# Routing stage of a two-block transformer kernel: six places for the copied scores, thirty early expert tiles

## The chip, the cores and the metric

The kernel runs on one core of a Trainium2 chip. The time is the device time of one execution in microseconds (us). Three runs of the kernel before gave 4100.52, 4090.88 and 4092.3 us; their median is 4092.3 us.

## What is computed

The program applies a two-layer transformer block and then a second block to 512 tokens of 1024 numbers, all in float32. The change lies in the last part of the second block, a layer of product-key experts (PEER). In the reference it reads:

```python
q = (xb @ w_pq).reshape(PEER_BLOCK, PEER_HEADS, 2, PEER_DKH)      # 8 heads, 2 halves of 128
s = jnp.einsum('thpd,hpkd->thpk', q, sub_keys)                     # 128 scores per half
sv, si = lax.top_k(s, PEER_TOPK)                                   # 16 best of each half
cand = (sv[:, :, 0, :, None] + sv[:, :, 1, None, :])...            # sums of the two halves
best, pos = lax.top_k(cand, PEER_TOPK)                             # 16 experts per head
g = jax.nn.softmax(best, axis=-1)
act = jax.nn.gelu(jnp.einsum('thkd,td->thk', expert_u[eidx], xb))
return jnp.einsum('thk,thkd->td', (g * act), expert_v[eidx])
```

There are 128 x 128 experts, each with a row of `expert_u` and a row of `expert_v`. Each token uses 8 x 16 = 128 of them.

## The kernel before, in words

The kernel is a sequence of stages with a barrier between them; in a stage each engine has its own list of instructions, written out by hand, and the engines wait for one another on semaphores. The order in each list is fixed. The second block ends with three stages. Three of the four blocks of 128 tokens (384 tokens, `DENSE`) go through the experts densely: the 16384 experts are cut into 128 tiles (`NT`) of 128 experts, and every tile is applied to all 384 tokens with a weight that is zero for experts not chosen. The fourth block gathers its own rows of `expert_u` and `expert_v` by indirect DMA. Products are made from a high and a low part of each operand (`HI`, `LO`; three passes, `PASSES`), so each tile of weights that arrives is cast to its high part by ScalarE and its low part is made by a subtraction elsewhere.

Each of the 128 tiles needs an "up" product (tile of `expert_u` times the tokens, 24 matmuls), a GELU, a scaling by the expert weights, and a "down" product (18 matmuls) that adds to a sum in PSUM. The up product and the GELU don't depend on the routing. So some tiles, listed in `EARLY` (line 2707) and spread evenly over the 128, get theirs ahead: the first `EARLY_ROUTE` = 24 of the list in the routing stage, the next `EARLY_SPREAD` = 12 in the spread stage. Their 384-wide results are written to DRAM (`early_acts`) and read back in the experts stage. The other tiles are `PLAIN`. A tile t is in the list where (t+1) x 36 // 128 exceeds t x 36 // 128: 3, 7, 10, 14, 17, 21, 24, 28, 31, 35 and so on up to 127.

**The routing stage** (`route_stage`, line 2712). There are 16 score sets j (8 heads with 2 halves). Lists of the engines:
- TensorE: for each j the projection (24 matmuls, line 2804), then the scores of j-1 (4 matmuls, line 2797) and then the up product of early tile j-4 (line 2786, `ups`); the rest of the early tiles follow after the last scores. `ups(e)` waits until the GELU of tile e-2 is done (`opened`).
- ScalarE (line 2877 on): copy of the query (2882), high part of the projection weights j+3 (`high`, 2852), copy of the scores j-1 from PSUM to the SBUF tile `peer_s` (2889), GELU of early tile j-5 (`activate`, 2866), high part of early tile j-2 (`high_u`, 2859). The copy of the scores waits until VectorE is through with the place it is to take (`topped`); everything behind it in the list waits too. After the loop the remaining early tiles follow. Before the GELU of the last two stands an Exp (2905) that waits for VectorE's result (`levelled`).
- GpSimd: low parts of the projection weights (2770) and of the early tiles (2765).
- VectorE: for each j the 16 best of 128 scores in four token blocks (`top_four`, lines 2921 to 2933), and after every second j the 16 best sums (`top_four` again, on `peer_cand`), their indices, and the expert numbers, made with comparisons against an iota (lines 2950 to 2978). After the last head come lines 2979 to 2992; then TensorE transposes (2839), ScalarE copies (2911), and the stage ends.
- SyncE issues the loads in one queue: projection weights, tiles of `expert_u`, stores of early results, keys.

**The spread stage** (`spread_stage`, line 2998) writes the dense expert weights to DRAM, with the second group of early tiles between.

**The experts stage** (`experts_stage`, line 3143). All lists run over t from 0 to 127. In turn t:
- TensorE: `downs(t)` (line 3241), then, where tile t+4 is plain, `ups(t + 4)` (3230).
- VectorE: `scale(t + 2)` (3351: result of the GELU times the expert weights; where tile t+2 is early it waits for the load of its stored result), where tile t+6 is plain `low_u(t + 6)` (3333), a row of the fourth block (3363 in the first half, 3373 in the second), `low_coef(t + 2)` (3356), `low_v(t + 2)` (3339), another row.
- ScalarE: `high_coef(t + 2)` (3299), `high_v(t + 2)` (3282), where tile t+6 is plain `high_u(t + 6)` (3275), where tile t+4 is plain the GELU `activate(t + 4)` (3292).
- SyncE's queue, lines 3195 to 3202. The function behind `load_weights` waits, for g of 2 or more, until `scale` has run for tile 4g-5; it loads the expert weights of four tiles (768 KB):

```python
for t in range(NT):
    if t - 1 in EARLY:
        load_act(t - 1)
    load_v(t)
    if plain(t + 5) and PLAIN.index(t + 5) >= 2 * AHEAD:
        load_u(PLAIN.index(t + 5))
    if t % G == 0 and t // G + 1 < NT // G:
        load_weights(t // G + 1)
```

- GpSimd issues the 256 indirect loads of rows (3215), four ahead of VectorE.

At the end TensorE waits for all rows before it turns the result, and VectorE adds it to `x`.

Of the kernel before, what the change touches and what calls it, by code (L numbers as in the profile page):

```python
# [23 lines left out]
P = 128  # L24
D = 1024
KB = D // P
T = 512
TB = T // P
# [87 lines left out]
def bank(ps, i, n=BANK):  # L116
    return ps[:, i * BANK:i * BANK + n]
# [939 lines left out]
def entry_places(nc, name, base, offset):  # L1057

    def at(part, start, *shape):
        return nc.alloc_sbuf_tensor_at(f"{name}_{part}", [P, *shape], F32, offset=base + 1024 * (offset + start))  # L1060

    N = Named()
    N.ln, N.rstd, N.work = at("ln", 0, T), at("rstd", 2, T), at("work", 4, T)
    N.tmp, N.raw = at("tmp", 6, 2, T), at("raw", 10, 2, T)
    return N
# [1601 lines left out]
def peer_places(nc, base):  # L2667

    def at(name, offset, *shape, dt=F32):
        return nc.alloc_sbuf_tensor_at(f"peer_{name}", [P, *shape], dt, offset=base + int(offset * 1024))  # L2670

    Q = Named()
    H2, H = PEER_HEADS * 2, PEER_HEADS
    Q.h = at("h", 0, 2, KB, T, dt=F32R)
    Q.raw, Q.w = at("raw", 32, 3, D), at("w", 44, 2, 3, D, dt=F32R)
    Q.keys, Q.q, Q.s = at("keys", 68, 4, P), at("q", 70, 2, T), at("s", 74, 2, TB, P)
    Q.sv, Q.si, Q.at = at("sv", 78, TB, H2, TOPK), at("si", 82, TB, H2, TOPK), at("at", 86, TB, H2, TOPK, dt=U32)
    Q.cand, Q.best = at("cand", 90, TB, 112), at("best", 92, TB, H, TOPK)
    Q.pos, Q.p4, Q.p2 = (at(n, 94 + o, TB, TOPK, dt=U32) for n, o in (("pos", 0), ("p4", 0.25), ("p2", 0.5)))
    Q.a, Q.b, Q.row = (at(n, 95 + o, TB, TOPK) for n, o in (("a", 0), ("b", 0.25), ("row", 0.5)))  # L2680
    Q.hot = at("hot", 96, 2, TB * TOPK, TOPK)
    Q.pick = at("pick", 104, TB, 3, P)
    Q.first, Q.z = at("first", 110, TB, H), at("z", 110.25, TB, H)
    Q.iota16, Q.ident = at("iota16", 110.5, TOPK), at("ident", 111, P, dt=F32R)
    Q.flat = at("flat", 112, P)
    Q.iota128, Q.pickT = at("iota128", 170, P), at("pickT", 171, 3, DENSE)
    Q.natural = at("natural", 178, D)
    Q.expert, Q.gate = at("expert", 182, P, dt=U32), at("gate", 182.5, P)
    Q.early_raw, Q.early_u = at("early_raw", 113, 4, D), at("early_u", 129, 2, 3, D, dt=F32R)
    Q.early_act = at("early_act", 153, KEPT, DENSE)  # L2690
    Q.hot_i, Q.hot_j = at("hot_i", 86, 16, P), at("hot_j", 94, 16, P)
    Q.table = at("table", 106, 2, P, P // 2)
    Q.raw_u, Q.u, Q.act = at("raw_u", 64, 4, D), at("u", 32, 2, 4, D, dt=F32R), at("act", 80, 4, DENSE)
    Q.minus, Q.far = at("minus", 80, 2, DENSE), at("far", 83, 2, P)
    Q.late_act = (Q.act[:, 3], at("late_act", 176, DENSE)[:, :])
    Q.rows = at("rows", 86, 4, D)
    Q.v, Q.raw_v = at("v", 102, 2, 4, D, dt=F32R), at("raw_v", 134, 4, D)
    Q.coef, Q.weight = at("coef", 150, 2, 4, DENSE, dt=F32R), at("weight", 162, 2, DENSE * 2 // P, 4, P // 2)
    Q.sum = at("sum", 174, D)
    Q.pre, Q.coef_own = at("pre", 183, P), at("coef_own", 183.5, P)  # L2700
    Q.y = at("y", 64, 3, D)
    Q.norm = entry_places(nc, "route_norm", base, 156)
    return Q


EARLY_ROUTE, EARLY_SPREAD = 24, 12
EARLY = [t for t in range(NT) if (t + 1) * (EARLY_ROUTE + EARLY_SPREAD) // NT > t * (EARLY_ROUTE + EARLY_SPREAD) // NT]
PLAIN = [t for t in range(NT) if t not in EARLY]
AHEAD, KEPT = 4, 6


def route_stage(nc, M, Q, d, early_dram, norm):

    H2, RING, BEHIND = 2 * PEER_HEADS, 3, 4
    with stage(nc, *[f"raw_here{n}" for n in range(RING)], *[f"keys_here{n}" for n in range(4)], "small_here", "hi_done",
# [127 lines left out]
        @block.scalar  # L2843
        def _(act):
            step = Steps(act, act_done)

            def high(j):

                act.wait_ge(raw_here[j % RING], 16 * (j // RING + 1))
                if j >= RING:  # L2850
                    act.wait_ge(q_done, j - RING + 1)
                act.copy(Q.w[:, HI, j % RING], Q.raw[:, j % RING]).then_inc(hi_done, 1)

            def high_u(e):

                act.wait_ge(u_here[e % 4], 16 * (e // 4 + 1))
                if e >= 3:
                    act.wait_ge(u_done, e - 2)
                act.copy(Q.early_u[:, HI, e % 3], Q.early_raw[:, e % 4]).then_inc(u_high, 1)

            def activate(e):

                act.wait_ge(u_done, e + 1)
                if e >= KEPT:
                    act.wait_ge(M.early_kept[e % KEPT], 16 * (e // KEPT))
                act.activation(Q.early_act[:, e % KEPT], bank(M.ps, 6 + e % 2, DENSE), ACT.Gelu).then_inc(opened, 1)

            act.preload_act_table_set(LN_EXP)
            entry_root(act, step, M, Q.norm, sums, root)
            high(0)  # L2870
            high(1)
            for k in range(KB):
                entry_high(act, M, Q.norm, shift_col, k, h_scaled, h_high)
                if k == 0:
                    high(2)
            act.copy(Q.ident[:, :], M.ident[:, :]).then_inc(ident_ready, 1)
            for j in range(H2 + 1):
                if j < H2:
                    act.wait_ge(q_done, j + 1)
                    if j >= 2:  # L2880
                        act.wait_ge(scored, j - 1)
                    act.copy(Q.q[:, j % 2], bank(M.ps, j % 2)).then_inc(q_copied, 1)
                    if 2 <= j and j + RING < H2:
                        high(j + RING)
                if j:
                    act.wait_ge(scored, j)
                    if j >= 3:
                        act.wait_ge(topped, j - 2)
                    act.copy(Q.s[:, (j - 1) % 2].rearrange("p b k -> p (b k)"), bank(M.ps, 2 + (j - 1) % 2)).then_inc(
                        s_copied, 1)  # L2890
                if j == 1:
                    high(RING)
                    high(RING + 1)
                if j > BEHIND:
                    activate(j - BEHIND - 1)
                if j >= 2:
                    high_u(j - 2)
            activate(H2 - BEHIND)
            high_u(H2 - BEHIND + 3)
            act.wait_ge(natural_done, 1)  # L2900
            step(act.copy(Q.natural[:, :], M.ps[:, 0:D]))
            for e in range(H2 - BEHIND + 1, EARLY_ROUTE):
                if e == EARLY_ROUTE - 2:
                    act.wait_ge(levelled, 1)
                    act.activation(Q.best[:, :, :, :], Q.best[:, :, :, :], ACT.Exp).then_inc(exped, 1)
                activate(e)
                if e + 3 < EARLY_ROUTE:
                    high_u(e + 3)
            for c in range(3):
                act.wait_ge(turned, c + 1)  # L2910
                step(act.copy(Q.pickT[:, c, :], bank(M.ps, 4 + c, DENSE)))

        @block.vector
        def _(dve):
            step = Steps(dve, dve_done)

            def top_four(rows, top, at):

                dve.wait_ge(dve_done, step.n)
                for b in range(TB):  # L2920
                    step.mark(dve.max(top[:, b, 0:8], rows[:, b]))
                for b in range(TB):
                    dve.wait_ge(dve_done, step.n - TB + 1)
                    step.mark(dve.max_index(at[:, b, 0:8], top[:, b, 0:8], rows[:, b]))
                for b in range(TB):
                    dve.wait_ge(dve_done, step.n - TB + 1)
                    step.mark(dve.match_replace(rows[:, b], top[:, b, 0:8], rows[:, b], -3.0e38))
                for b in range(TB):
                    dve.wait_ge(dve_done, step.n - TB + 1)
                    step.mark(dve.max(top[:, b, 8:16], rows[:, b]))  # L2930
                for b in range(TB):
                    dve.wait_ge(dve_done, step.n - TB + 1)
                    step.mark(dve.max_index(at[:, b, 8:16], top[:, b, 8:16], rows[:, b]))
                dve.wait_ge(dve_done, step.n)
# [7 lines left out]
            dve.wait_ge(small_here, 32)  # L2942
            for j in range(H2):
                dve.wait_ge(s_copied, j + 1)
                top_four(Q.s[:, j % 2], Q.sv[:, :, j], Q.at[:, :, j])
                dve.sem_inc(topped, 1)
                if j % 2 == 0:
                    continue
# [665 lines left out]
```

## Time and profile before

| what | value |
|---|---|
| median of three runs | 4092.3 us |
| span of the profiled execution | 4097.2 us |
| its own time: the only run not below that span | 4100.52 us |
| routing stage, first scores to the barrier | 2731 to 2975 us |
| spread stage | 2975 to 3137 us |
| experts stage, from its first down product | 3167 to 4081 us |
| end: last rows, turning, output | 4081 to 4097 us |

All positions are us from the start of the span. PE is TensorE, DVE VectorE, ACT ScalarE, POOL GpSimd; SPq is SyncE's issue of a DMA. The stages were told apart by the lines that run in them.

### The profile page before, as it was taken

The numbers are of one execution on the slowest core, as the hardware profiler recorded it, in microseconds if no ns is written. First come the engines' busy times: TensorE is split into PE (matmuls) and PEld (weight loads), VectorE is DVE, ScalarE is ACT, GpSimd is POOL, SyncE is SP. The second block draws the span as 40 slices with busy tenths as digits, with TensorE's granted clock in tenths as the row PEclk, the third lists the DMA queues.
The fourth block names the chain that finished last, engine by engine and source line by source line (L and its number), as shares of the span: only waits on it lengthen the run. The fifth ranks groups of instructions, "written<-read, shape, count | busy, mean of one in ns | idle before, by whom it ended". The sixth has DMA issues, their size and how long they took to land. (4 is left out here: it accounts for less than half of the span.)

```text
span 4097.2 us, 50066 instructions
## 1 busy us (share of the span) xinstructions
PE 3660.3 (89%) x17647; PEld 3043.6 (74%) x17647; DVE 2619.2 (64%) x5003; ACT 1554.6 (38%) x2760; POOL 611.3 (15%) x508
## 2 busy tenths in 40 slices
PE   3887899999988888999997988988887999999999
PEld 2666777788866677777776845667887888888887
DVE  6766433577566553256775655559996677767777
ACT  3344434332334443433223333432286333333332
POOL 2100000101030000011001200043300222322232
PEclk8999999999999999999999988999998999999999
DMA  6322122345221112234441200023256888888887
GB/s 246 108 93 70 37 72 84 118 174 219 89 83 46 51 36 68 67 111 169 169 177 65 76 6 6 19 90 101 82 196 246 297 303 299 309 305 287 294 310 269
DMA packets 180825, 598.73 MB, mean 146 GB/s; under 512 B 18944, under 2 KB 55552, under 8 KB 177280
## 3 DMA queue, kind: packets, MB, share of 16 engines
q1 hardware_dynamic: 129488, 409.78, 28.4%
q0 software_dynamic: 51120, 186.14, 13.0%
q8 instruction: 126, 2.06, 0.2%
q14 instruction: 91, 0.75, 0.1%
HBM read 559.15 MB, written 36.70 MB: 145 GB/s over the span
## 5 line engine op out<-in xcount | busy, mean ns | idle before, releaser
L389 PE MATMUL ps<-mix_w,mix_h 128*128 128x384 f32 (+1 forms) x2304 | 536.0, 383 | 55.2 <-DVE mix_h L1103 22.7
L3241 PE MATMUL ps<-peer_v,peer_coef 128*128 128x512 f32 x2304 | 548.6, 394 | 22.1 <-DVE peer_coef L3356 14.8
L389 PEld LDWEIGHTS ps<-mix_w,mix_h 128*128 128x128 f32 x2304 | 423.9, 196 | 160.3 <-issue 51.6
L3241 PEld LDWEIGHTS ps<-peer_v,peer_coef 128*128 128x128 f32 x2304 | 436.1, 190 | 112.1 <-issue 15.1
L3230 PE MATMUL ps<-peer_h,peer_u 128*128 128x384 f32 x2208 | 402.1, 337 | 3.6 <-PEq L102 3.6
L3230 PEld LDWEIGHTS ps<-peer_h,peer_u 128*128 128x128 f32 x2208 | 390.0, 189 | 10.8 <-issue 3.9
L1260 PE MATMUL ps<-mix_h,mlp_u 128*128 128x512 f32 x1344 | 317.3, 398 | 17.7 <-DVEq L1416 17.7
L1260 PEld LDWEIGHTS ps<-mix_h,mlp_u 128*128 128x128 f32 x1344 | 258.8, 193 | 74.0 <-DVEq L1416 19.4
L823 DVE TENSOR_TENSOR mix_w<-mix_raw,mix_w 128x1024 fp32r<-128x1024 f32 (+1 forms) x136 | 153.4, 1143 | 240.0 <-ACT mix_w L612 240.0
L1271 PE MATMUL ps<-mlp_coef,mlp_v 128*128 128x512 f32 x1152 | 263.1, 389 | 0.0
L3333 DVE TENSOR_TENSOR peer_u<-peer_raw_u,peer_u 128x1024 fp32r<-128x1024 f32 x88 | 107.9, 1226 | 239.8 <-ACT peer_u L3275 239.8
L1271 PEld LDWEIGHTS ps<-mlp_coef,mlp_v 128*128 128x128 f32 x1152 | 216.3, 188 | 44.9
L3299 ACT CAST peer_coef<-peer_act 128x384 fp32r<-128x384 f32 x128 | 65.6, 513 | 450.0 <-DVE peer_act L3351 439.5
L3215 POOL DMA_INDIRECT peer_rows<-in_u_rows,peer_expert x128 | 134.1, 1048 | 530.2 <-DVE peer_pre L3363 341.5
L3215 POOL DMA_INDIRECT peer_rows<-in_v_rows,peer_expert x128 | 137.6, 1075 | 319.6 <-DVE peer_sum L3373 300.1
L381 PE MATMUL ps<-mix_h,mix_w 128*128 128x512 f32 x768 | 184.8, 395 | 0.0
L612 ACT CAST mix_w<-mix_raw 128x1024 fp32r<-128x1024 f32 (+1 forms) x164 | 157.9, 982 | 51.9 <-PE ps L563 23.0
L1046 POOL TENSOR_TENSOR mix_o<-mix_qn 128x512 f32<-128x512 f32 x2 | 3.6, 1800 | 1149.2 <-ACT mix_qn L597 1149.2
L3373 DVE SCALAR_TENSOR_TENSOR peer_sum<-peer_rows,peer_coef_own,peer_sum 128x1024 f32<-128x1024 f32 x127 | 162.5, 1280 | 3.5 <-DMA peer_rows<-in_v_rows,peer_expert 3.2
L381 PEld LDWEIGHTS ps<-mix_h,mix_w 128*128 128x128 f32 x768 | 141.4, 188 | 30.3
L3339 DVE TENSOR_TENSOR peer_v<-peer_raw_v,peer_v 128x1024 fp32r<-128x1024 f32 x128 | 156.2, 1220 | 8.4 <-ACT peer_v L3282 8.3
L3363 DVE CUSTOM_DVE_ANT_0 peer_rows<-peer_rows,peer_natural 128x1024 f32<-128x1024 f32 x128 | 156.0, 1219 | 2.5 <-DMA peer_rows<-in_u_rows,peer_expert 2.5
(559 smaller groups left out, 6699.6 us busy)
## 6 DMA issues: line engine op xcount, KB each, us to landing
peer_raw_v<-in_v_tiles SPq DMA_DIRECT2D x128, 512.0 KB
peer_raw_u<-in_u_tiles SPq DMA_DIRECT2D x104, 512.0 KB, 4.9
mlp_tiles<-in_w_ada POOLq DMA_DIRECT2D x96, 512.0 KB, 4.6
mix_raw<-in_w_rest SPq DMA_DIRECT2D x68, 512.0 KB, 3.7
mlp_raw_v<-in_w_down SPq DMA_DIRECT2D x16, 2048.0 KB, 8.1
mlp_raw_u<-in_w_up SPq DMA_DIRECT2D x56, 512.0 KB, 9.1
mix_raw<-in_w_a SPq DMA_DIRECT2D x48, 512.0 KB, 3.9
expert_weights<-peer_table SPq DMA_DIRECT2D x6, 4096.0 KB, 12.3
```

What stands on the lines that cost most here:

```text
L381: last = pe.matmul(proj(u), V.w[:, x, i % SLOTS_W, k * P:(k + 1) * P], M.H[:, y, k], start=k + n == 0, stop=k == KB - 1 and n == 2)
L389: last = pe.matmul(proj(u, n_cols), M.H[:, x, k, b * P:(b + 1) * P], V.w[:, y, i % SLOTS_W, k % 2 * n_cols:(k % 2 + 1) * n_cols], start=k ...
L612: act.copy(V.w[:, HI, i % SLOTS_W, 0:n], V.raw[:, i % RAWS, 0:n]).then_inc(hi_done, 1)
L823: dve.tensor_tensor(V.w[:, LO, i % SLOTS_W, 0:n], V.raw[:, i % RAWS, 0:n], V.w[:, HI, i % SLOTS_W, 0:n], ALU.subtract).then_inc(lo_dve, 1)
L1260: last = pe.matmul(bank(M.ps, j), E.u[:, a, j % SLOTS, k * P:(k + 1) * P], E.h[:, b, k], start=k + n == 0, stop=k == KB - 1 and n == 2)
L1271: last = pe.matmul(bank(M.ps, 4 + m % 4), E.v[:, a, j, m * P:(m + 1) * P], E.coef[:, b, j], start=j + n == 0, stop=j == G - 1 and n == 2)
L3215: pool.indirect_dma_start(Q.rows[:, n % 4], None, d["u_rows" if n < P else "v_rows"], bass.IndirectOffsetOnAxis(ap=Q.expert[:, n % P:n % P ...
L3230: last = pe.matmul(bank(M.ps, 6 + i % 2, DENSE), Q.u[:, x, i % 4, k * P:(k + 1) * P], Q.h[:, y, k, 0:DENSE], start=k + n == 0, stop=k == K ...
L3241: last = pe.matmul(bank(M.ps, 2 * b + half), Q.coef[:, x, t % 4, b * P:(b + 1) * P], Q.v[:, y, t % 4, half * BANK:(half + 1) * BANK], star ...
L3339: dve.tensor_tensor(Q.v[:, LO, t % 4], Q.raw_v[:, t % 4], Q.v[:, HI, t % 4], ALU.subtract).then_inc(v_ready, 1)
L3363: dve.tensor_tensor_reduce(Q.rows[:, n % 4], Q.rows[:, n % 4], Q.natural[:, :], 1.0, 0.0, ALU.mult, ALU.add, accum_out=Q.pre[:, n:n + 1]). ...
L3373: dve.scalar_tensor_tensor(Q.sum[:, :], Q.rows[:, n % 4], Q.coef_own[:, n - P:n - P + 1], Q.sum[:, :], ALU.mult, ALU.add).then_inc(rows_us ...
```

## The change

The tile of copied scores gets four more places in memory that is free at that time, so there are six. The copy of score set j-1 waits for the top-16 of set j-7, where it waited for that of set j-3. `EARLY_ROUTE` goes from 24 to 30. The list `EARLY` is then of 42 tiles, again spread evenly: 3, 6, 9, 12, ... 60, 63, 67, 70, ... 124, 127. It is the list by which all three stages go, so that the experts stage makes up products for 86 tiles instead of 92, reads back 42 results instead of 36, and meets the early tiles at other positions. The spread stage still takes the last twelve of the list.

```diff
-    Q.keys, Q.q, Q.s = at("keys", 68, 4, P), at("q", 70, 2, T), at("s", 74, 2, TB, P)
+    Q.keys, Q.q = at("keys", 68, 4, P), at("q", 70, 2, T)
+    near, far = at("s", 74, 2, TB, P), at("s_far", 162, 4, TB, P)
+    Q.s = [near[:, 0], near[:, 1], far[:, 0], far[:, 1], far[:, 2], far[:, 3]]
...
-EARLY_ROUTE, EARLY_SPREAD = 24, 12
+EARLY_ROUTE, EARLY_SPREAD = 30, 12
 EARLY = [t for t in range(NT) if (t + 1) * (EARLY_ROUTE + EARLY_SPREAD) // NT > t * (EARLY_ROUTE + EARLY_SPREAD) // NT]
 PLAIN = [t for t in range(NT) if t not in EARLY]
 AHEAD, KEPT = 4, 6
+KEPT_S = 6
...
                 if j:
                     act.wait_ge(scored, j)
-                    if j >= 3:
-                        act.wait_ge(topped, j - 2)
-                    act.copy(Q.s[:, (j - 1) % 2].rearrange("p b k -> p (b k)"), bank(M.ps, 2 + (j - 1) % 2)).then_inc(
+                    if j > KEPT_S:
+                        act.wait_ge(topped, j - KEPT_S)
+                    act.copy(Q.s[(j - 1) % KEPT_S].rearrange("p b k -> p (b k)"), bank(M.ps, 2 + (j - 1) % 2)).then_inc(
                         s_copied, 1)
...
                 dve.wait_ge(s_copied, j + 1)
-                top_four(Q.s[:, j % 2], Q.sv[:, :, j], Q.at[:, :, j])
+                top_four(Q.s[j % KEPT_S], Q.sv[:, :, j], Q.at[:, :, j])
```

## Rows read from the trace of the kernel before

**Rows 1.** Two stretches: busy us (instructions) of PE, PEld, DVE, ACT, POOL; granted clock, DMA share, GB/s.

```profile
2731.00:2975.00 244.00, 205.93 (x1065) 190.38 (x1065) 227.39 (x922) 69.58 (x100) 92.48 (x37) 0.93 0.29 90
...
3167.00:4081.00 914.00, 906.66 (x4440) 809.64 (x4440) 665.51 (x848) 305.77 (x430) 267.84 (x252) 0.99 0.83 296
```

**Rows 2.** Waits in the routing stage: who waited for whom, us in total, times, longest.

```profile
ACT peer_s L2889 <- DVEq L2946: 41.6, 6, 15.7
...
PE ps L2786 <- ACT peer_early_act L2866: 32.6, 8, 7.5
```

**Rows 3.** TensorE in order of time, routing stage: start, us, what [idle before, releaser].

```profile
2921.39 45.99 PE L2786 MATMUL ps<-peer_h,peer_early_u 128*128 128x384 f32 x264
2971.87 2.15 PE L2839 MATMUL ps<-ident,peer_pick 128*128 128x128 f32 x9 [4.49 <-DVEq L2995]
```

**Rows 4.** VectorE in order of time, routing stage: heads 1, 5 and 6 begin; the last ends.

```profile
2764.47 0.87 DVE L2921 MAX8 peer_sv<-peer_s 128x8 f32<-128x128 f32 x4
...
2882.73 0.87 DVE L2921 MAX8 peer_sv<-peer_s 128x8 f32<-128x128 f32 x4
...
2908.09 0.87 DVE L2921 MAX8 peer_sv<-peer_s 128x8 f32<-128x128 f32 x4
...
2967.94 0.19 DVE L2979 COPY peer_first<-peer_best 128x32 f32<-128x32 f32 x1
```

**Rows 5.** A collision: VectorE's casts of the first head.

```profile
2750.78 2.42 DVE L2961 CAST peer_row<-peer_p 128x64 f32<-128x64 uint32 x1
...
2755.59 0.20 DVE L2963 CAST peer_b<-peer_pos 128x64 f32<-128x64 uint32 x1
```

**Rows 6.** GpSimd in order of time, at the first cast of rows 5.

```profile
2750.75 2.40 POOL L2770 TENSOR_TENSOR peer_w<-peer_raw,peer_w 128x1024 fp32r<-128x1024 f32 x1 [6.70 <-ACT peer_w L2852]
```

**Rows 7.** The chain of waits, experts stage: start, us, one down product and one up product.

```profile
3178.18 4.12 PE ps L3241 x18
3182.31 4.18 PE ps L3230 x24
```

**Rows 8.** VectorE's low parts of up tiles, two stretches of the experts stage: distances between starts.

```profile
3371.57 1.23 DVE L3333 TENSOR_TENSOR peer_u<-peer_raw_u,peer_u 128x1024 fp32r<-128x1024 f32 x1 [2.48 <-ACT peer_u L3275]
3379.64 1.23 DVE L3333 TENSOR_TENSOR peer_u<-peer_raw_u,peer_u 128x1024 fp32r<-128x1024 f32 x1 [2.48 <-ACT peer_u L3275]
3392.08 1.23 DVE L3333 TENSOR_TENSOR peer_u<-peer_raw_u,peer_u 128x1024 fp32r<-128x1024 f32 x1 [2.48 <-ACT peer_u L3275]
...
3888.80 1.23 DVE L3333 TENSOR_TENSOR peer_u<-peer_raw_u,peer_u 128x1024 fp32r<-128x1024 f32 x1 [2.48 <-ACT peer_u L3275]
3896.98 1.23 DVE L3333 TENSOR_TENSOR peer_u<-peer_raw_u,peer_u 128x1024 fp32r<-128x1024 f32 x1 [2.48 <-ACT peer_u L3275]
3909.61 1.23 DVE L3333 TENSOR_TENSOR peer_u<-peer_raw_u,peer_u 128x1024 fp32r<-128x1024 f32 x1 [2.48 <-ACT peer_u L3275]
```

**Rows 9.** VectorE's scalings (line 3351) of tiles 28, 60, 85 and 92 (counted from 0).

```profile
3360.45 0.56 DVE L3351 TENSOR_TENSOR peer_act<-peer_act,peer_weight 128x384 f32<-128x384 f32 x1 [4.22 <-DMA peer_act<-early_acts]
...
3593.22 0.56 DVE L3351 TENSOR_TENSOR peer_act<-peer_act,peer_weight 128x384 f32<-128x384 f32 x1 [5.04 <-DMA peer_act<-early_acts]
...
3772.64 0.56 DVE L3351 TENSOR_TENSOR peer_act<-peer_act,peer_weight 128x384 f32<-128x384 f32 x1 [3.21 <-DMA peer_act<-early_acts]
...
3827.82 0.56 DVE L3351 TENSOR_TENSOR peer_act<-peer_act,peer_weight 128x384 f32<-128x384 f32 x1 [4.36 <-DMA peer_act<-early_acts]
```

**Rows 10.** All of those waits in the experts stage.

```profile
DVE peer_act L3351 <- DMA peer_act<-early_acts: 18.7, 8, 5.0
```

**Rows 11.** SyncE's queue before the scaling of tile 28: start, us of the issue.

```profile
3352.35 0.38 SPq L3178 DMA_DIRECT2D peer_weight<-expert_weights  x1
3352.77 0.70 SPq L3186 DMA_DIRECT2D peer_act<-early_acts  x1
```

**Rows 12.** TensorE: an idle time in the experts stage, and its wait for VectorE's last row.

```profile
3600.29 7.23 PE L3241 MATMUL ps<-peer_v,peer_coef 128*128 128x512 f32 x18 [2.70 <-DVE peer_v L3339]
...
4086.22 0.88 PE L3261 MATMUL ps<-ident,peer_y 128*128 128x128 f32 x3 [5.26 <-DVE peer_sum L3373]
```

## The prediction

> **What bounds the kernel now.** I read the stretches first, to place the stages, then the waits in the routing stage, then each engine in order of time. In the routing stage VectorE works 227.39 of 244 us and TensorE 205.93 [rows 1]. ScalarE waits 41.6 us, in six waits, for a place for the copied scores, and TensorE 32.6 us, in eight, for the GELU that stands behind those copies in ScalarE's list [rows 2]. VectorE's work paces the stage: its last head is done at 2967.94 [rows 4], just after TensorE's early products (2921.39 + 45.99 = 2967.38), and TensorE then waits 4.49 us for VectorE before the closing transposes [rows 3]. So both end together, and the stage can't get shorter by freeing TensorE.
>
> In the experts stage TensorE looks like the bound: busy 906.66 of 914 us [rows 1]. The reader should look at VectorE's rhythm instead. From one low part of an up tile to the next is 8.07 us in a turn that has one (3371.57 to 3379.64), and a turn without one adds 12.44 - 8.07 = 4.37; in the second half they are 8.18 and 12.63 - 8.18 = 4.45. Each long turn has the same 2.48 us wait for ScalarE's cast, the third cast after the scaling, so this is a loop of two engines without slack [rows 8]. TensorE needs 4.12 + 4.18 = 8.30 and 4.12 us for the same turns [rows 7]. Thus the two are level: VectorE's loop is 0.23 us faster or 0.12 faster in a long turn and 0.25 or 0.33 slower in a short one. And the end of the kernel hangs on VectorE: TensorE waits 5.26 us for its last row [rows 12].
>
> **What stalls that loop.** VectorE waits eight times, 18.7 us in all, for the stored result of an early tile [rows 10]. Three of the long ones are at tiles 28, 60 and 92 (4.22, 5.04, 4.36), mean 4.54 [rows 9]. Before tile 28, SyncE issues the expert weights at 3352.35 and the stored result right behind, at 3352.77 [rows 11], and it is used at 3360.45, 7.68 us after its issue [rows 9]. The code says why it is so late: where t is a multiple of 4, SyncE's queue stands at the weights until the scaling of tile t-1, and the result of tile t is behind it. Only one turn of VectorE is left, that which holds the low part of tile t+3; and where t+3 is early too, it is a short one, of 4.37 us. All three tiles are of this kind (31, 63, 95 are early). The multiples of 4 whose turn is long (24, 56, 88, 120) and those of the kind "one past a multiple of 4, with t+3 early" (21, 53, 85, 117) have more time: 85 waits 3.21 [rows 9], and all others together 18.7 - 13.62 - 3.21 = 1.87.
>
> **The change part by part.**
> - Copies without the wait: ScalarE gets 41.6 us back, which shortens nothing by itself, since VectorE sets the end. It lets TensorE recover up to 32.6 us. I take 26, as the loads of projection weights still hold ScalarE; bounds 22 and 32.6.
> - Six more up products in this stage: 6 x 4.18 = 25.1 us of TensorE [rows 7], which fit in those 26, so it would end at about 2967. Six GELUs and six casts on ScalarE, six loads of 512 KB and six stores of 192 KB on SyncE's queue go beside it: cost nothing while VectorE ends later. If that cover were gone they would cost what rival three costs.
> - Six more low parts on GpSimd. One runs from 2750.75 to 2753.15 [rows 6], and VectorE's cast that begins at 2750.78 lasts until 2753.20, 2.42 us, where its like lasts 0.20 [rows 5]. Price of an average one: a head without collisions takes 2908.09 - 2882.73 = 25.36 us; the seven from 2764.47 to 2967.94 take 203.47, so 203.47 - 7 x 25.36 = 26 were lost, and with 4.3 in the head of rows 5 (2.22 in its first cast, about as much in the next) 30, over the 37 GpSimd instructions [rows 4, 1]: 0.8 each. 6 x 0.8 = 5 us, on the path. Bounds: 0, and 6 x 2.4 = 14.4, all of them hitting. The Trainium skill (SBUF — State Buffer, "Who interferes with whom") speaks against the change here: VectorE and GpSimd share a port pair, and the one that comes second "fully blocks" for the whole instruction. Taken for every instruction it would give the 14.4; I stay with the 5, since much of VectorE's work in a head (the searches for maxima) runs beside GpSimd undelayed.
> - Spread stage: the same twelve tiles' worth of work, nothing.
> - Experts stage, six tiles turn from plain to early: six long turns of VectorE's loop become short, 6 x (8.12 - 4.41) = -22.3 us. (TensorE would save 25.1.)
> - The same six, and the new positions: the early tiles are now 3 apart, so each has t+3 early as well. Multiples of 4 among them: 12, 24, 36, 48, 60, 76, 88, 100, 112 (at 124 no weights are left to load). That makes nine waits of the kind of 28, 60 and 92 instead of three: 9 x 4.54 = 40.9 us. Bounds of one: 3.5 and 5.1.
> - One past a multiple of 4: 9, 21, 33, ... 121, ten instead of four. They waited 3.21 + at most 1.87 over four; I take 0.9 each, 9 us. Bounds 0 and 16.
> - Taken away: the 18.7 us of waits of before.
>
> In the experts stage: -22.3 - 18.7 + 40.9 + 9 = +8.9. TensorE can't hide this: VectorE gains on it only 2 x 0.23 - 0.25 = 0.2 us in three turns of the first half and loses in the second, while a wait of 4.54 comes every twelve; after two or three of them its lead is used up. It has happened before: TensorE idles 2.70 us at 3600.29, right after the wait of tile 60, and its next down product then takes 7.23 instead of 4.12 [rows 12, 7].
>
> Sum: +5 +9 = +14 us. The profiled execution took 4100.52 (span 4097.2), so the changed kernel would take 4114.5 beside it. That run is 0.2% above the median; against the median, 4092.3 + 14 = 4106.
>
> **Rivals.**
> 1. TensorE paces the experts stage and the waits vanish in VectorE's lead (ends faster). For it: 906.66 of 914 us busy [rows 1], and the tiles 24, 56, 88 and 120 have their share of 1.87 us only. Then only the work counts: -25.1 + 5 = -20, 4072 us. It decides as long as the waits together stay under VectorE's lead, some 6 us (the waits of 28 and 60, 4.22 + 5.04, left one idle time of 2.70: 6.6 were absorbed). Against it: rows 8 and 12, and 50 us of waits. The Trainium skill (Perfetto Trace Analysis, "Identifying the Most-Contended Engine") would go this way: optimise the engine with the highest occupancy first, for TensorE judged by its weight loads; those are busy 809.64 of 914 us against VectorE's 665.51 [rows 1]. Chance 0.1.
> 2. The new waits come, but shorter, as the queue empties while VectorE stands: 3.5 each, none one past a multiple of 4, and GpSimd's extra work falls into the searches: -22.3 - 18.7 + 31.5 = -9.5, up to +3 with some collisions. About 4090 us, no change. Chance 0.15.
> 3. TensorE ends the routing stage. It decides if it recovers under 20 of the 32.6 us. With 16 it would end at 2967.4 + 25.1 - 16 = 2976.5, past VectorE's 2973, and with a clock lowered after idle times some us more: +8 there instead of +5, and with the upper bounds of the waits +12 to +16 in the experts stage: about 4115 us. Chance 0.13.
>
> **How the numbers follow.** A measurement of this kernel tells about 0.3%, 12.3 us, from no change. The forecast case has 0.62; its centre of +14 lies just past that limit, so 0.4 of it is slower and 0.22 the same. Rival 1 gives 0.09 faster and 0.01 the same, rival 2 0.15 the same, rival 3 0.13 slower. Together: faster 0.09, same 0.38, slower 0.53. Range: down with nine waits of 3.5 and no collisions it is -9.5, up with 5.1 each, 16 and 14.4 it is +35; both ends at once are unlikely. 4086 to 4120 leaves out rival 1 and some 0.08 at the top.
>
> **What the profile after would show.** The waits of the copies at line 2889 for VectorE near zero; TensorE's transposes at line 2839 beginning at 2975 to 2980 instead of 2971.87; a head free of GpSimd no longer there. In the experts stage 2064 matmuls at line 3230; the waits of line 3351 for stored results about 50 us in 12 or more, nine of them at 3.5 to 5.1; idle times of TensorE before line 3241 at most of these, and TensorE busy some 25 us less in a stage 9 us longer. The forecast is wrong if those waits stay under 30 us, or if they are there and the stage is shorter nonetheless.

## The result, and the profile after

| kernel | median, us | runs | against the kernel before (95% interval) |
|---|---|---|---|
| before | 4096.98 (4090.38 to 4104.29) | 15 | |
| changed | 4109.55 (4099.95 to 4117.86) | 15 | 1.0032 (1.0025 to 1.0039) |

The change makes the kernel 0.32% slower, 12.6 us between the medians; the forecast was +14 against the median of three runs that was known then (4092.3), which gave 4106. The profiled execution of the changed kernel has a span of 4100.9 us and took 4102.54 us. That is 7 us under its median, while the profiled one of before was 3.5 us over its own. So the two single spans differ by only 3.7 us, and the medians carry the result.

The same two stretches as in [rows 1], of the kernel after: busy us (instructions) of PE, PEld, DVE, ACT, POOL, then the granted clock, DMA share and GB/s.

```profile
2731.00:2980.00 249.00, 222.86 (x1197) 207.63 (x1195) 234.01 (x922) 76.40 (x110) 107.44 (x43) 0.96 0.34 106
3172.00:4085.00 913.00, 884.94 (x4286) 783.99 (x4285) 656.29 (x838) 295.75 (x415) 272.12 (x252) 0.99 0.83 295
```

TensorE has 21.7 us less to do in the experts stage (884.94 against 906.66), and the stage is no shorter. The waits in the routing stage:

```profile
PE ps L2842 <- DVEq L2998: 12.5, 1, 12.5
PE ps L2789 <- ACT peer_early_act L2869: 12.2, 7, 2.9
```

The row for the copies of scores waiting for VectorE, 41.6 us in [rows 2], is gone, and TensorE's waits for the GELU went from 32.6 to 12.2 us. TensorE ends its early products at 2892.98 + 70.95 = 2963.93 and then waits 12.5 us for VectorE, whose last head ends later than in [rows 4]. Below are the rows of TensorE, then VectorE's first search in the kernel before, then its first search and the end of its last head in the kernel after:

```profile
2892.98 70.95 PE L2789 MATMUL ps<-peer_h,peer_early_u 128*128 128x384 f32 x408
2976.47 2.15 PE L2842 MATMUL ps<-ident,peer_pick 128*128 128x128 f32 x9 [12.53 <-DVEq L2998]
```

```profile
2733.01 0.87 DVE L2921 MAX8 peer_sv<-peer_s 128x8 f32<-128x128 f32 x4 [3.76 <-ACT peer_s L2889]
```

```profile
2730.86 0.87 DVE L2924 MAX8 peer_sv<-peer_s 128x8 f32<-128x128 f32 x4 [3.90 <-ACT peer_s L2892]
...
2972.53 0.19 DVE L2982 COPY peer_first<-peer_best 128x32 f32<-128x32 f32 x1
```

From the first search to the end of the last head VectorE takes 2972.53 - 2730.86 = 241.7 us; in the kernel before this was 2967.94 - 2733.01 = 234.9.

VectorE's waits in the experts stage, after, with those of TensorE (compare [rows 10, 12]):

```profile
DVE peer_act L3354 <- DMA peer_act<-early_acts: 45.9, 13, 6.0
...
PE ps L3244 <- DVE peer_v L3342: 27.9, 11, 4.8
```

The waits for stored results are 45.9 us instead of 18.7. Nine of the thirteen are at the tiles 12, 24, 36, 48, 60, 76, 88, 100 and 112: 6.00, 5.71, 4.92, 5.01, 3.98, 4.82, 3.52, 3.64 and 4.56 us, mean 4.68. The other four, 3.7 us together, are at 33, 45, 85 and 109, all one past a multiple of 4. TensorE now idles eleven times behind them. Tile 12, in SyncE's queue and on VectorE:

```profile
3238.33 0.38 SPq L3181 DMA_DIRECT2D peer_weight<-expert_weights  x1
3238.75 0.61 SPq L3189 DMA_DIRECT2D peer_act<-early_acts  x1
```

```profile
3248.21 0.56 DVE L3354 TENSOR_TENSOR peer_act<-peer_act,peer_weight 128x384 f32<-128x384 f32 x1 [6.00 <-DMA peer_act<-early_acts]
```

It is the same picture as tile 28 in [rows 11, 9]: the result is asked for right behind 768 KB of weights, 9.46 us before it is used, and VectorE stands 6.00 us for it. In the chain of waits over the experts stage, the two matmul lines had 40.6% and 29.1% before and have 20.6% and 14.9% after, and the loads of stored results went from 5.4% to 12.5%:

```profile
by line: PE ps L3244 20.6%; PE ps L3233 14.9%; DMA peer_act<-early_acts 12.5%; issue 9.9%; DVE peer_sum L3376 8.1%; DVE peer_rows L3366 7.6%; DVE peer_v L3342 6.6%; ACT peer_v L3285 5.3%; ACT peer_u L3278 4.7%; DVE peer_act L3354 3.4%; DVE 
```

### The profile page after: what moved, and what is told of

It reads as the page before. It is cut to its first block and busy times, and to the rows that moved or that the text cites. A ratio compares the mean times of both kernels' runs of the same rounds, so it can differ in the third digit from the quotient of the medians.

```text
span 4100.9 us, 50074 instructions
## 1 busy us (share of the span) xinstructions
PE 3660.3 (89%) x17647; PEld 3037.9 (74%) x17647; DVE 2618.7 (64%) x4997; ACT 1553.9 (38%) x2760; POOL 632.5 (15%) x514
## 5 line engine op out<-in xcount | busy, mean ns | idle before, releaser
L389 PEld LDWEIGHTS ps<-mix_w,mix_h 128*128 128x128 f32 x2304 | 424.7, 196 | 161.0 <-issue 50.7
L3233 PE MATMUL ps<-peer_h,peer_u 128*128 128x384 f32 x2064 | 375.0, 336 | 3.6 <-PEq L102 3.6
L3233 PEld LDWEIGHTS ps<-peer_h,peer_u 128*128 128x128 f32 x2064 | 363.7, 188 | 10.4 <-issue 3.9
L381 PEld LDWEIGHTS ps<-mix_h,mix_w 128*128 128x128 f32 x768 | 141.4, 188 | 30.3
## 6 DMA issues: line engine op xcount, KB each, us to landing
expert_weights<-peer_table SPq DMA_DIRECT2D x6, 4096.0 KB, 12.2
```

Source lines behind the costliest of these rows:

```text
L381: last = pe.matmul(proj(u), V.w[:, x, i % SLOTS_W, k * P:(k + 1) * P], M.H[:, y, k], start=k + n == 0, stop=k == KB - 1 and n == 2)
L389: last = pe.matmul(proj(u, n_cols), M.H[:, x, k, b * P:(b + 1) * P], V.w[:, y, i % SLOTS_W, k % 2 * n_cols:(k % 2 + 1) * n_cols], start=k ...
L3233: last = pe.matmul(bank(M.ps, 6 + i % 2, DENSE), Q.u[:, x, i % 4, k * P:(k + 1) * P], Q.h[:, y, k, 0:DENSE], start=k + n == 0, stop=k == K ...
```

## The experiments

**Each part of the change alone.** First the six places with 24 early tiles:

```diff
-EARLY_ROUTE, EARLY_SPREAD = 30, 12
+EARLY_ROUTE, EARLY_SPREAD = 24, 12
```

> Six places, 24 early tiles. Theory A (VectorE ends the routing stage, and each GpSimd subtraction costs it about 0.8 us by collision): the waits of line 2892 for VectorE go from 41.6 us to about 0, TensorE ends its early products 20 to 30 us earlier, and the time stays within 4 us of the kernel before, as the number of GpSimd instructions is the same. Rival B (the missing places held up the stage): the time falls by 10 us or more.

Measured: 4098.73 us, 1.0005 (0.9995 to 1.0014) of the kernel before. The copies no longer wait and TensorE ends its early products at 2939.4, 28 us earlier than in [rows 3]. It then stands and waits for VectorE:

```profile
PE ps L2842 <- DVEq L2998: 35.2, 1, 35.2
```

So the places alone bring nothing, as theory A has it. But VectorE's 240.1 us from first search to last head are 5 more than before, with as many GpSimd instructions (37). This is taken up below, where VectorE and GpSimd are looked at together.

Then thirty early tiles with the two places of before (the same line, 24 to 30, in the kernel before).

> Thirty early tiles, two places. Theory A: TensorE can't recover its waits, so its last early product ends some 20 to 25 us later than in the kernel before, at about 2990, and the routing stage with it; the experts stage is as in the changed kernel (nine waits of about 4.7 us, 45 us in all). Time 15 to 25 us above the changed kernel, 30 us above the one before. Rival B (the loss of the changed kernel comes from its six places, by their traffic or their position): this kernel is level with the one before or faster.

Measured: 4124.36 us, 1.0063 (1.0047 to 1.0078), 26 us above the kernel before and 15 above the changed one, at the lower edge of what was expected. VectorE's last head ends at 2971.83, but TensorE works until 2992.75, 25.4 us later than before, and the transposes follow it:

```profile
2959.83 32.92 PE L2786 MATMUL ps<-peer_h,peer_early_u 128*128 128x384 f32 x189
2993.34 1.20 PE L2839 MATMUL ps<-ident,peer_pick 128*128 128x128 f32 x9 [0.58 <-ACT peer_early_act L2866]
```

The waits for stored results are 50.7 us, nine of them at the same nine tiles. The loss in the experts stage comes with the thirty tiles. The six places are what keeps the routing stage from losing more: its transposes begin at 2993.34 here and at 2976.47 in the changed kernel, 17 us apart.

**The queue.** The load of a stored result is put ahead of the weights, one turn earlier. It still waits for its own condition, a free place in the tile of results:

```diff
             for t in range(NT):
-                if t - 1 in EARLY:
-                    load_act(t - 1)
+                if t in EARLY:
+                    load_act(t)
                 load_v(t)
...
-            if NT - 1 in EARLY:
-                load_act(NT - 1)
```

> The changed kernel, with the load of a stored result ahead of the weights in SyncE's queue, one turn earlier (load_act(t) at the head of turn t). Theory A: the 45.9 us of waits at line 3354 fall under 5 us, VectorE's loop loses 40 us, and then TensorE (128 x 4.12 + 83 x 4.18 = 874 us) or the loop (848 + 7) sets the stage: 38 to 44 us below the changed kernel, 26 to 32 us below the kernel before. Rival B (TensorE or DMA traffic paces the stage and the waits are hidden): within 5 us of the changed kernel. Rival C (the results arrive no earlier, because the queues behind them are full): waits move to other loads, gain under 15 us.

Measured: 4055.94 us, 0.99 (0.9884 to 0.9916) of the kernel before, 54 us below the changed kernel, 43 below the one before. There is no wait left for a stored result; that of tile 12 is now asked for 22.9 us before it is used:

```profile
3212.22 0.33 SPq L3189 DMA_DIRECT2D peer_act<-early_acts  x1
```

```profile
3235.09 0.55 DVE L3352 TENSOR_TENSOR peer_act<-peer_act,peer_weight 128x384 f32<-128x384 f32 x1
```

The transfer itself is no faster. From issue to landing the 42 loads take 11.1 us in the median in the changed kernel and 11.0 here, and that of tile 12 took 9.37 us there, right behind the weights, and 9.43 here. So the results were late because they were asked for late; a slower transfer behind the 768 KB doesn't show in these numbers.

From the scaling of tile 3 to that of tile 127 it takes 858.6 us instead of 900.7: 42.1 less, for 45.9 us of waits taken away. TensorE is the bound now, 869.92 of 872 us busy:

```profile
3168.00:4040.00 872.00, 869.92 (x4283) 777.13 (x4281) 654.91 (x836) 298.90 (x420) 264.57 (x251) 1.00 0.86 309
```

The total fell by more than the expected 38 to 44. In the profiles 5.1 us of it lie in the routing stage, which the edit doesn't touch (236.5 us of VectorE's work against 241.7), and the profiled execution of the changed kernel was 7 us under its median.

The same edit in the kernel before:

> The kernel before with the same reordering. Theory A: its 18.7 us of waits go; TensorE's work (128 x 4.12 + 89 x 4.18 = 899 of 914 us) leaves 15 us to gain at most: 8 to 15 us below the kernel before, and the reordered changed kernel is 15 to 22 us below this one, which is what six up products are worth when the loads don't stand in the way (25.1 - 5). Rival B: no change.

Measured: 4081.97 us, 0.996 (0.9946 to 0.9973), that is 11 to 22 us less (17 between the medians, where 8 to 15 was expected). The waits are gone, and the scalings from tile 3 to tile 127 take 881.3 us instead of 895.7. With the queue in this order, thirty tiles and six places are worth 4081.97 - 4055.94 = 26 us, above the 15 to 22 expected and close to the 25.1 us of TensorE's work that leave the experts stage.

**Number or position.** The kernel before, with 36 early tiles and two places, and only other positions:

```diff
-EARLY = [t for t in range(NT) if ...]
+EARLY = [3, 9, 12, 15, 21, 24, 27, 33, 36, 39, 45, 48, 51, 57, 60, 63, 67, 70, 73, 76, 79, 85, 88, 91, 94, 97, 100, 103,
+         106, 109, 112, 115, 118, 121, 124, 127]
```

> The kernel before (24 + 12 early tiles, two places), with only the positions of the 36 early tiles changed so that nine multiples of 4 (12, 24, ... 112) have an early tile three further on, where three had. Theory A: nine waits of 3.5 to 6.0 us for stored results instead of three, 45 us of waits instead of 18.7, with no other work changed: 20 to 30 us above the kernel before. Rival B (what costs is the number of early tiles, 42 instead of 36): no change.

Measured: 4123.19 us, 1.0063 (1.0051 to 1.0075), 21 to 31 us more, from nothing but where the early tiles stand.

```profile
DVE peer_act L3352 <- DMA peer_act<-early_acts: 47.2, 14, 5.4
```

The waits grew by 47.2 - 18.7 = 28.5 us and the median by 27.6 (4123.19 against 4095.55). The reverse: the changed kernel with its 42 early tiles off the multiples of 4.

```diff
-EARLY = [t for t in range(NT) if ...]
+EARLY = [t for t in range(NT) if t % 4 == 3 or (t > 1 and t % 12 == 1)]
```

> The changed kernel (30 + 12 early tiles, six places, queue as it was), with the 42 early tiles at 3, 7, 11, ... 127 and 13, 25, ... 121, none a multiple of 4. Theory A: the waits for stored results go from 45.9 to under 10 us, and the time is 30 to 45 us below the changed kernel, 20 to 32 us below the one before. Rival B (number, not position): as the changed kernel.

Measured: 4078.55 us, 0.996 (0.9947 to 0.9973): 31 us below the changed kernel, 11 to 22 below the one before, where 20 to 32 was expected. Ten waits are left, all one past a multiple of 4, and together more than I had allowed:

```profile
DVE peer_act L3354 <- DMA peer_act<-early_acts: 15.1, 10, 3.9
```

The rest of the miss is in the routing stage, where VectorE took 246.5 us in this profile. So it is not the number of early tiles that costs, but how many of them have their load behind the weights.

**VectorE and GpSimd in the routing stage.** On top of e3, low parts of early tiles on GpSimd are cut to 8 of 1024 columns; the rest of them is left out, so these up products lack a part of their low half. This is done in the first kernel for the last six tiles, in the second for all but the first three (`e < 3`):

```diff
+                n = D if e < EARLY_ROUTE - 6 else 8
-                pool.tensor_tensor(Q.early_u[:, LO, e % 3], Q.early_raw[:, e % 4], Q.early_u[:, HI, e % 3],
+                pool.tensor_tensor(Q.early_u[:, LO, e % 3, 0:n], Q.early_raw[:, e % 4, 0:n], Q.early_u[:, HI, e % 3, 0:n],
```

> The changed kernel with the stored results first in the queue (run e3), and the last six low parts of early tiles on GpSimd cut to 8 of 1024 columns (the rest of these low parts is left out). Theory A (a GpSimd subtraction costs VectorE 0.8 us): VectorE's work in the routing stage, 236.5 us from the first search to the end of the last head in e3, is 2 to 7 us shorter, and the time 0 to 5 us below e3, as TensorE's early products end at 2964. Rival B (VectorE's length has other causes): 236 to 242 us.

Measured: 4057.07 us, level with e3, and VectorE takes 236.4 us against e3's 236.5, where theory A had 2 to 7 us less. The rows say why. The six short parts come after 2934, and in e3's profile a single VectorE instruction was lengthened from there on, by 1.55 us. In the profile of the changed kernel, whose collisions up to that point are nearly those of e7, three of its instructions met the last six low parts and lost 2.24, 2.08 and 2.08 us; e7 has none of them. Here is one of the three with the GpSimd instruction that it met, and the same VectorE instruction in e7:

```profile
2936.72 3.30 DVE L2972 TENSOR_TENSOR peer_hot<-peer_b,peer_iota 128x1024 f32<-128x1024 f32 x1
...
2936.36 2.57 POOL L2768 TENSOR_TENSOR peer_early_u<-peer_early_raw,peer_early_u 128x1024 fp32r<-128x1024 f32 x1 [1.76 <-ACT peer_early_u L2862]
```

```profile
2936.50 1.23 DVE L2973 TENSOR_TENSOR peer_hot<-peer_b,peer_iota 128x1024 f32<-128x1024 f32 x1
```

So what six low parts cost depends on what VectorE does at that moment: 6.4 us in one profile, 1.55 in another.

> As e7, with 27 of the 30 low parts of early tiles cut to 8 columns (the rest of them is left out). Theory A: 27 x 0.8 = 22 us less of VectorE's work in the routing stage, 213 to 220 us instead of 236.5, most heads near 25.4 us; then TensorE's early products end the stage at 2964, so the time falls by 4 to 8 us only. Rival B: 236 to 242 us.

Measured: 4036.68 us, 19 below e3 and 20 below e7, where 4 to 8 was expected. VectorE takes 2945.49 - 2731.20 = 214.3 us, 22.2 less than in e3, 0.82 for each of the 27.

```profile
2731.20 0.87 DVE L2925 MAX8 peer_sv<-peer_s 128x8 f32<-128x128 f32 x4 [3.92 <-ACT peer_s L2893]
...
2945.49 0.19 DVE L2983 COPY peer_first<-peer_best 128x32 f32<-128x32 f32 x1
```

So the collisions are real and their mean price is right. What was wrong was TensorE as a stop at 2964: its early products ended at 2952.4. The likely reason is that a shorter low part also shortens the round of SyncE, ScalarE and GpSimd through which the projection weights come: the last of their low parts begins at 2843.90 instead of 2859.65, and ScalarE waits 63.2 us for these weights instead of 86.5.

As one execution says little about the small differences, the changed kernel and that of e1 ran once more.

> The changed kernel once more, for the spread of VectorE's work in the routing stage from one execution to the next (241.7 us in its first profile; the same stage took 236.5 in e3 and 246.5 in e6). If the length hangs on where GpSimd's subtractions happen to fall: anything from 236 to 247 us. If it were a fixed price of six more of them: 241 to 243 us.

> Six places and 24 early tiles once more, for the same reason (240.1 us in e1; 234.9, 235.9 and 236.4 with two places in the kernel before, e4 and e5). If the places alone lengthen VectorE's work, by moving GpSimd's subtractions: 238 us or more. If e1 was chance: 234 to 237 us.

They took 4108.43 and 4099.5 us, with 245.5 and 239.1 us of VectorE's work: outside the 241 to 243 of a fixed price, and above the 237 of chance.

VectorE's work in the routing stage, first search to end of the last head, us. The last column counts the VectorE instructions in it that took over 0.3 us longer than the same instruction takes elsewhere, and adds up what they lost:

| places, early tiles there | profiles | mean | lengthened (us lost) |
|---|---|---|---|
| 2, 24 (before, e4, e5) | 234.9, 235.9, 236.4 | 235.7 | 16 (30.3), 16 (31.4), 16 (31.8) |
| 2, 30 (e2) | 240.4 | 240.4 | 18 (35.8) |
| 6, 24 (e1, e11) | 240.1, 239.1 | 239.6 | 19 (35.5), 19 (34.5) |
| 6, 30 (changed, e3, e6, e10) | 241.7, 236.5, 246.5, 245.5 | 242.6 | 19 (36.9), 17 (31.9), 22 (41.8), 22 (40.9) |
| 6, 36 (e9) | 242.8 | 242.8 | 20 (38.2) |
| e7, e8 | 236.4, 214.3 | | 16 (31.6), 5 (9.7) |

Every one of these lengthened instructions overlaps a subtraction of GpSimd, and the loss is 1.8 to 2.0 us apiece in the mean of each profile. Take the loss away, and 204.6 to 204.8 us are left in all thirteen profiles. So VectorE's own work is the same everywhere, and the whole difference in this length, between the kernels and between executions of one of them, is how many of its instructions meet a subtraction. None of its searches for maxima is among them, though dozens of these overlap a subtraction in each profile.

The places alone lengthen the stage by 3.9 us, seen twice, with three collisions more and no GpSimd instruction more. That ScalarE, no longer held, lets the subtractions run at other times is the likely reason. The changed stage varies by 10 us over four profiles.

**A better kernel.** With the queue in the order of e3, the waits no longer punish early tiles, so more can be tried: e3 with `EARLY_ROUTE` = 36.

> Run e3 with 36 early tiles in the routing stage instead of 30. Theory A: TensorE ends its early products 25 us later, about 2989 instead of 2963.7, and becomes the end of the routing stage, 19 us later than in e3; the experts stage loses 25 us of TensorE: 4049 to 4058 us, level with e3 (4055.94) or a little below. Rival B (VectorE still ends the routing stage): 20 us below e3.

Measured: 4050.63 us, 0.9882 (0.9857 to 0.9908), 48 us below the kernel before and 59 below the changed one. TensorE ends its early products at 2989.0, 25.3 later than in e3, and ends the routing stage; what the experts stage gains, this nearly takes back. In the profiles the scaling of tile 3 comes 24.5 us later than in e3, and from there to tile 127 it takes 27.8 us less:

```profile
2949.83 39.16 PE L2789 MATMUL ps<-peer_h,peer_early_u 128*128 128x384 f32 x225
2989.58 1.20 PE L2842 MATMUL ps<-ident,peer_pick 128*128 128x128 f32 x9 [0.58 <-ACT peer_early_act L2869]
```

Against e3 (4055.94, 4 runs from 4054.48 to 4061.13, this one 4048.73 to 4052.09) the gain is small. The runs don't overlap, but they were not taken side by side, and the intervals of the two against the kernel before do (0.9857 to 0.9908, and 0.9884 to 0.9916). A gain over e3 is likely and not shown.

## Why the prediction was right

- **The routing stage is VectorE's.** Shown by e1: with the copies freed and no tile added, nothing is gained. TensorE recovered 32.6 - 12.2 = 20 us of waits, under the 22 set as the lower bound; it still ended at 2963.9, as the idle times that went had also been followed by slow matmuls. Before, five up products that followed idle times of 3.0 to 7.5 us took 5.7 to 6.9 us, where others take 4.4, and the granted clock up to the end of the early products was 0.93; after, only two took 6 us and the clock was 0.99. In all TensorE gained 2967.4 + 25.1 - 2963.9 = 28.6 us, where the prediction took 26. Rival 3's point of decision (under 20 recovered) was thus nearly reached, and yet TensorE ended 8.6 us before VectorE's last head: the rival's arithmetic left out that the clock comes back when the waits go.
- **+5 us there for six more subtractions.** The size held, 242.6 - 235.7 = 6.9 us in the means; the reason held in part. That it is collisions is shown: without them the length is 204.6 to 204.8 us in every profile. The mean price of 0.8 us each is shown by e8 (0.82). But e1 and e11 have +3.9 with no subtraction more, and e7 has six fewer full ones and no gain against e3. A mean price holds for many; for six, it matters more when they fall. How the 6.9 splits between six more and other moments is not settled by so few profiles with such a spread, and that a term of 5 came so near in a stage that varies by 10 is in part luck.
- **Six long turns become short, -22.3.** The end of the last head to the scaling of tile 3 took 3175.10 - 2967.94 = 207.2 us before (205.7 and 208.7 in e1 and e11), 201.4 and 202.2 in the two profiles of the changed kernel: -5.4 in the means, for the one of the six that lies there (-3.7 in the sum). The other five are in the next line.
- **Nine waits of 4.54.** Nine, at the tiles named, of 4.68 us. The kind one past a multiple of 4 gave 3.7 us in the first profile and 7.8 in e10, where 9 was put down. From the scaling of tile 3 to that of tile 127 it took 900.7 and 906.1 us, against 895.7, 890.1 and 895.2 before (with e1 and e11): 903.4 - 893.7 = +9.7. The forecast had +8.9 + 3.7 = +12.6 for this stretch: five turns, -18.6, and +31.2 of waits. The waits in fact grew by (45.9 + 51.9)/2 - (18.7 + 14.9 + 20.9)/3 = 30.7.
- The three terms add to 6.9 - 5.4 + 9.7 = +11 us, against 12.6 in the medians. The forecast had 5 - 3.7 + 12.6 = +14: its misses of 2 to 3 us in each term, not all of one sign, partly cancel.
- **Rival 1**, TensorE at 99% busy as the bound, is refuted by e5: no work was changed, the early tiles were moved, and 21 to 31 us were lost. It becomes true once the queue is in the order of e3 and e4, and there six tiles bring their 25 us. The Trainium skill's advice to begin with the engine of highest occupancy (Perfetto Trace Analysis, "Identifying the Most-Contended Engine") thus names the engine whose work is worth something only after the waits are out.
- **Rival 2** had shorter waits, 3.5 each; the smallest of the nine was 3.52, the mean 4.68.

## What to carry to other kernels

A stage where one engine is 99% busy can still be paced by a loop of two others that is just as long; look at the distances between equal instructions, and see whether their waits are always the same length. When a list of exceptions (here the early tiles) is made longer, its positions move too, and a load that stands behind a blocking wait in an in-order queue is late where its position meets the period of that wait, so list the positions before counting the work saved. A load whose own condition is met early should stand ahead of one that waits longer: that one move was worth 17 us in the kernel before and 54 in the changed one.

## What the runs showed beyond what was expected

The same routing program took VectorE between 236.5 and 246.5 us in four profiles, and the whole difference is collisions: 17 to 22 of them on top of the same 204.6 to 204.8 us of work. In [rows 5, 6] one subtraction holds one cast for its whole length; the page "SBUF — State Buffer" of the Trainium skill ("Who interferes with whom") says that issue order decides who blocks, and this trace agrees with it there (the cast begins 0.03 us after the subtraction, takes 2.42 us and ends 0.05 us after it). Whether a shift of a microsecond turns a free head into one that meets two or three such holds, as that suggests, was not tried by itself.

Such collisions and the spread of the waits for stored results (45.9 and 51.9 us in two profiles) should also show in the times of the changed kernel, which range over 18 us. They are no wider than those of the kernel before, whose runs, taken four times, ranged over 14, 16, 7 and 20 us. So nothing here shows that the change made the time less steady.
